# Second adaLN shift weighted and added over K by VectorE, with one TensorE sum over partitions

**Profile.** The page is one execution under the profiler, slowest core; times in us unless marked ns, Lnnn a source line. Parts: engine busy times, 40 slices in busy tenths (PEclk is TensorE's granted clock), DMA queues, the critical chain, the costliest instruction groups (busy, mean ns, idle before and its releaser), DMA issues.

```text
span 432.9 us, 7325 instructions; the slowest of 8 cores (430.4 to 432.9 us)
## 1 busy us (share of the span) xinstructions
PE 408.9 (94%) x2988; PEld 369.6 (85%) x2988; DVE 194.7 (45%) x452; ACT 143.0 (33%) x316; POOL 7.4 (2%) x15
## 2 busy tenths in 40 slices
PE   0599999999999999999999999999999999999993
PEld 0278787867767879999999999969999999999993
DVE  3444456999568453685523143474332332310002
ACT  2235466666344235502462420345110110111111
POOL 1000000000000001000040000000000000000000
PEclk9999999999999999999999999999999999999998
DMA  7998999923845557674665477799998778678201
GB/s 181 297 314 246 298 328 335 320 69 128 253 151 181 195 146 263 226 243 156 207 223 195 134 254 241 233 333 304 319 335 266 270 274 260 222 250 257 94 2 56
DMA packets 15874, 98.00 MB, mean 226 GB/s; under 512 B 2016, under 2 KB 2400, under 8 KB 5600
## 3 DMA queue, kind: packets, MB, share of 16 engines
q1 hardware_dynamic: 15840, 97.53, 69.3%
HBM read 96.34 MB, written 1.18 MB: 225 GB/s over the span
## 4 chain that ended last, share of the span: by engine, by line
PE 83%; DMA 6%; DVE 5%; ACT 2%; SPq 1%; issue 1%; DVEq 0%; ACTq 0%
PE p_products L1434 53%; PE p_products L1358 12%; DMA sb_raw_weights<-w_ada 6%; PE p_products L1287 3%; PE p_products L1399 2%; PE p L1240 2%; PE p L1383 1%; PE p L1266 1%; PE p L1551 1%; PE p_products L1346 1%; PE p L1253 1%; PE p L1346 1%; PE p L1583 1%; DVE sb_squares L753 1%; PE p L1372 1%
## 5 line engine op out<-in xcount | busy, mean ns | idle before, releaser
L1434 PE MATMUL p_products<-sb_middle,sb_raw_weights 128*128 128x148 f32 x1216 | 158.3, 289 | 0.0
L1434 PEld LDWEIGHTS p_products<-sb_middle,sb_raw_weights 128*128 128x128 f32 x1216 | 154.7, 189 | 1.2 <-issue 0.8
L1358 PE MATMUL p_products<-sb_weight_halves,sb_h_prefix_halves 128*128 128x512 f32 x288 | 69.3, 396 | 0.0
L1358 PEld LDWEIGHTS p_products<-sb_weight_halves,sb_h_prefix_halves 128*128 128x128 f32 x288 | 53.4, 188 | 15.1 <-issue 4.3
L1434 PE MATMUL p_products<-sb_hidden,sb_raw_weights 128*128 128x148 f32 x352 | 44.5, 289 | 0.0
L1434 PEld LDWEIGHTS p_products<-sb_hidden,sb_raw_weights 128*128 128x128 f32 x352 | 44.4, 190 | 0.0
L696 ACT ACTIVATE sb_gate_with_history<-p_products 128x296 f32<-128x296 f32 x11 | 4.6, 417 | 50.7 <-PE p_products L1434 47.7
L1195 DVE TENSOR_SCALAR sb_gate_with_history<-sb_gate_with_history,sb_constants 128x8 f32<-128x8 f32 x11 | 2.5, 231 | 41.1 <-ACT sb_gate_with_history L696 41.1
L1287 PE MATMUL p_products<-sb_middle,sb_raw_weights 128*128 128x149 f32 x128 | 20.1, 316 | 0.0
L1287 PEld LDWEIGHTS p_products<-sb_middle,sb_raw_weights 128*128 128x128 f32 x128 | 18.6, 208 | 0.1
L1434 PE MATMUL p_products<-sb_merged,sb_raw_weights 128*128 128x148 f32 x128 | 16.3, 289 | 0.0
(11 more groups left out here) (268 smaller groups left out, 497.0 us busy)
## 6 DMA issues: line engine op xcount, KB each, us to landing
sb_raw_weights<-w_main SPq DMA_DIRECT2D x48, 1024.0 KB, 6.6
sb_raw_weights<-w_ada SPq DMA_DIRECT2D x24, 1024.0 KB, 13.6
sb_raw_weights<-w_down SPq DMA_DIRECT2D x8, 1024.0 KB, 5.5
sb_raw_weights<-w_main SPq DMA_DIRECT2D x8, 512.0 KB, 15.0
sb_x_prefix<-x_prefix SPq DMA_DIRECT2D x7, 512.0 KB, 15.5
sb_raw_weights<-w_down SPq DMA_DIRECT2D x4, 768.0 KB, 4.7
sb_x_own<-x_own SPq DMA_DIRECT2D x1, 592.0 KB, 6.8
y<-sb_y_out SPq DMA_DIRECT2D x2, 296.0 KB, 2.1
```

The costliest lines, as they stand in the source:

```text
L1358: last = pe.matmul(zi(j) if part else zf(j), hp[:, j % 2, a, k, :], halves[:, k // 2, b, at:at + HW], start=(q == 0 and k == 0), stop=(q = ...
L1434: last = pe.matmul(pz[:, bank, i * T:(i + 1) * T], unit(m)[:, at:at + P], moving[:, k0 + k, :], start=start, stop=stop, skip_group_check=n ...
```

**Starting point.**

| | before |
|---|---|
| time, median of 3 | 434.29 us |
| the profiled execution's own time | 434.68 us |
| its span on the slowest core | 432.9 us |
| spans of the 8 cores | 430.4 to 432.9 us |
| TensorE busy | 408.9 us, 94% |
| VectorE busy | 194.7 us, 45% |
| ScalarE busy | 143.0 us, 33% |
| HBM read over the span | 96.34 MB, 225 GB/s for the core with its writes |
| the chain that ended last | TensorE 83%, DMA 6%, VectorE 5%, ScalarE 2% |

**Reference program.**

```python
cs = jax.nn.silu(c)
ada = cs @ w_ada[l] + b_ada[l]                       # K = 1024, 6 * 1024 columns
sh1, sc1, gt1, sh2, sc2, gt2 = jnp.split(ada[:, None, :], 6, axis=-1)
h = rmsnorm(x, g_pre_mix[l]) * (1.0 + sc1) + sh1
m, S, cb = token_mixer(h, ...)
x = x + gt1 * rmsnorm(m, g_post_mix[l])
h = rmsnorm(x, g_pre_ffn[l]) * (1.0 + sc2) + sh2
ff, fb = conv_ffn(h, ...)
x = x + gt2 * rmsnorm(ff, g_post_ffn[l])
```

**Change tried.** TensorE no longer multiplies units 16 to 19. Their loads move from before the gate products to places behind units 15 to 18 of the main weights. VectorE weights each unit by the conditioning and adds it into two running sums of 128 x 1024 (one for each conditioning vector), in 16 steps spread over `steps[17]` to `steps[21]`, four steps for a unit; the slot of a unit is held until its four steps are done. After product 24 TensorE sums the running sums over partitions in four matmuls, and after product 26 it makes the columns that used to be made after product 6.

```diff
-ADA_SHIFT2 = {PRE - 2: (16, 17), PRE - 1: (18, 19)}
-ADA_LATE = {N_UP - 1: (20, 21, 22, 23)}
+ADA_LATE = {15: (16,), 16: (17,), 17: (18,), 18: (19,), N_UP - 1: (20, 21, 22, 23)}
+SHIFT2_STEPS = {17: (0, 3), 18: (3, 6), 19: (6, 9), 20: (9, 13), 21: (13, 16)}
...
-    [("ada", a) for a in range(KD, 2 * KD + KD // 2)]
+    [("ada", a) for a in range(KD, 2 * KD)]
 for _m in range(SPLIT, N_UNITS):
     LOADS += [("main", _m)] + [("ada", _a) for _n, _product in enumerate(PRODUCTS) if _product[0] == _m
                                for _a in ADA_LATE.get(_n, ())]
...
+        shift2_sums = sb(mix, "shift2_sums", [P, 2, 1024])
...
                         was, v = LOADS[n - RAW_SLOTS]
-                        if was == "ada":
-                            hold("ada_mm", v + 1)
+                        if was == "ada" and 2 * KD <= v < 2 * KD + 4:
+                            hold("shift2_steps", 4 * (v - 2 * KD) + 4)
+                        elif was == "ada":
+                            hold("ada_mm", v + 1 if v < 2 * KD else v - 2)
...
-                steps[5] += [own_logf, shift2_ready]
+                def shift2_sum(first, end):
+
+                    for step in range(first, end):
+                        k, c = divmod(step, 2)
+                        n = LOAD_OF["ada", 2 * KD + k // 2]
+                        w, sums = raw[:, n % RAW_SLOTS, k % 2 * 1024:(k % 2 + 1) * 1024], shift2_sums[:, c]
+                        if k % 2 == 0 and c == 0:
+                            dve.wait_ge(sem(f"raw_in{n % RAW_SLOTS}"), 16 * landings(n))
+                        if k == 0:
+                            dve.tensor_scalar(sums, w, silu_c[:, k, c:c + 1], None, ALU.mult).then_inc(sem("shift2_steps"), 1)
+                        else:
+                            dve.wait_ge(sem("shift2_steps"), step - 1)
+                            dve.scalar_tensor_tensor(sums, w, silu_c[:, k, c:c + 1], sums, ALU.mult, ALU.add) \
+                                .then_inc(sem("shift2_steps"), 1)
+
+                steps[5] += [own_logf]
+                for n, (first, end) in SHIFT2_STEPS.items():
+                    steps[n] += [lambda first=first, end=end: shift2_sum(first, end)]
+                steps[25] += [lambda: keep_ada_rows(2)]
+                steps[27] += [shift2_ready]
...
+                def shift2_rows():
+
+                    pe.wait_ge(sem("sum_rows"), 2)
+                    pe.wait_ge(sem("shift2_steps"), 16)
+                    pe.wait_ge(sem("o_rstd"), 1)
+                    for j in range(4):
+                        last = pe.matmul(p6[COND * j:COND * (j + 1), :], sum_rows[:, j // 2, :],
+                                         shift2_sums[:, j // 2, j % 2 * 512:(j % 2 + 1) * 512], start=True, stop=True)
                     last.then_inc(sem("ada_mm"), 1)
...
-                    for a in ADA_SHIFT2.get(j, ()):
-                        ada_of_section(a)
...
-                steps[6] += [lambda: section_columns(2)]
+                steps[24] += [shift2_rows]
+                steps[26] += [lambda: section_columns(2)]
```

More of the change, by code:

```diff
@@ L170, in build @@
         M_bias = sb(top, "middle", [P, KD, T + 1])
+        sum_rows = sb(top, "sum_rows", [P, 2, COND])
         M, bias_column = M_bias[:, :, 0:T], M_bias[:, :, T]
@@ L397, in _ @@
                 pool.memset(silu_c[:, :, :], 0.0).then_inc(sem("silu_zero"), 1)
+                link(pool.memset(sum_rows[:, :, :], 0.0))
+                pool.memset(sum_rows[:, 0, 0:1], 1.0).then_inc(sem("sum_rows"), 1)
+                pool.memset(sum_rows[:, 1, 1:2], 1.0).then_inc(sem("sum_rows"), 1)
                 pool.wait_ge(sem("const_in"), 16)
@@ L789, in keep_ada_rows @@
                 def keep_ada_rows(r):
-                    dve.wait_ge(sem("ada_mm"), (0, 16, 20, 24)[r])
+                    dve.wait_ge(sem("ada_mm"), (0, 16, 17, 21)[r])
                     if r >= 2:
@@ L913, in _ @@
                 kd_of(PRE - 1)
-                keep_ada_rows(2)
                 dve.wait_ge(sem("s_mm"), PRE)
@@ L1244, in ada_of_section @@
                 def ada_of_section(a):
-                    n, (r, u) = LOAD_OF["ada", a], divmod(a - 2 * KD, KD // 2)
+                    n, u = LOAD_OF["ada", a], a - 2 * KD - KD // 2
                     pe.wait_ge(sem(f"raw_in{n % RAW_SLOTS}"), 16 * landings(n))
                     if u == 0:
-                        pe.wait_ge(sem("ada_rows"), r + 1)
-                        if r == 1:
-                            pe.wait_ge(sem("o_rstd"), 1)
+                        pe.wait_ge(sem("ada_rows"), 2)
                     for j in range(4):
@@ L1254, in ada_of_section @@
                                          raw[:, n % RAW_SLOTS, j * 512:(j + 1) * 512], start=(u == 0), stop=(u == KD // 2 - 1))
+                    last.then_inc(sem("ada_mm"), 1)
+                def shift2_rows():
[5 more added lines that the diff above has]
+                                         shift2_sums[:, j // 2, j % 2 * 512:(j % 2 + 1) * 512], start=True, stop=True)
                     last.then_inc(sem("ada_mm"), 1)
@@ L1303, in section_columns @@
                     pe.wait_ge(sem("ada_rows"), r)
-                    if r == 2:
-                        pe.wait_ge(sem("ms_read"), PRE + 1)
-                    else:
+                    if r == 3:
                         pe.wait_ge(sem("readout"), 1)
@@ L1534, in diagonal @@
                     pe.wait_ge(sem("silu"), 2)
-                    pe.wait_ge(sem("ada_read"), 2)
+                    pe.wait_ge(sem("ms_read"), PRE + 1)
                     for hd in range(H):
@@ L1626, in mixer_squares @@
                     if not last_pair:
-                        pe.wait_ge(sem("o_rstd"), 1)
+                        pe.wait_ge(sem("ada_read"), 2)
                         pe.wait_ge(sem("mixer_summed"), 3)
```

**Estimate beforehand.** TensorE was taken to bound the kernel where the change acts; 434.3 - 2.8 + 9.5 + 3.5 + 0.4 gave some 445 us, or 446 with the slow restart; forecast 445.3 us, range 440.5 to 449.5.

**Outcome.** Slower: a run takes 6.5% more time than it did.

| | before | after |
|---|---|---|
| time, median | 434.29 us (434.13 to 434.71) | 462.60 us (461.61 to 462.92) |
| ratio, 95% interval | | 1.0648 (1.0636 to 1.0661) |
| the profiled execution's own time | 434.68 us | 462.92 us |
| its span on the slowest core | 432.9 us | 461.1 us |
| spans of the 8 cores | 430.4 to 432.9 us | 453.0 to 461.1 us |

The account below looks back on a forecast made before the run.

Parts of the forecast that it names:

- the slow restart of TensorE: TensorE after standing still: it may run slowly, as its first 16 records took 1.98 us against 1.00 later; given 1 us.
- what the late loads cost after product 24: Up products behind product 24: the prediction's sum held no term for late loads there.
- TensorE saves 2.8 us: TensorE's chain: eight adaLN unit products, 3.7 us, go and four matmuls, about 0.93 us, come back; 2.8 us gained.
- TensorE waits 9.5 us for unit 19: Ahead of product 19: unit 19's load waits for VectorE's fourth step behind product 18's gate; TensorE stands still about 9.5 us.
- It waits 3.5 us for unit 21: Ahead of product 21: unit 21's load waits for the eighth step behind product 19's gate; about 3.5 us more.
- 0.4 us are lost to the last steps and the readout: VectorE's last steps and the readout behind them: perhaps 0.4 us lost.

**Why the prediction was wrong.**

The main cause of the 28.3 us is a slot that is given back late. Weights come in units of 1 MB into seven slots, in a fixed order. Main unit 19, the weights of product 19, goes into the slot that adaLN unit 16 (a part of the weights of the second shift) holds until the fourth of VectorE's 16 steps is done; that step stood behind VectorE's part of product 18, so the load could not even be issued before product 18, the one just ahead, had ended. With the 16 steps moved to earlier products, behind VectorE's other work for each, and nothing else changed, the kernel took 430.45 us, against 433.96 for the kernel before in the same runs (ratio 0.9919, interval 0.9901 to 0.9937). The direction and this cause were forecast; the size, 445.3 us with a range to 449.5, was not. Two terms of the sum failed: the slow restart of TensorE, put at 1 us, and what the late loads cost after product 24, put at nothing.

Point by point, on the slowest core, against the kernel with the steps moved (spans 461.1 and 428.2 us, 32.9 us apart; 1.9 of them lie ahead of product 4):

- **TensorE saves 2.8 us** (two pieces of 1.85 us go, 0.93 come back). The sum over partitions took 0.99 us. With the waits out of the way the kernel gained 3.5 us, with an interval of 2.7 to 4.3.
- **TensorE waits 9.5 us for unit 19.** Held: 8.3 to 11.4 us on the eight cores. The step took 1.3 us and the load 7.95 on the slowest core, where 1.2 and 6 were taken.
- **It waits 3.5 us for unit 21, and 0.4 us are lost to the last steps and the readout.** 0.94 us for unit 21 and 1.6 us for unit 23: 2.5 in all where 3.9 were taken. The first came out small in part by luck: the load took 5.1 us where 6 were taken, and the last readouts of product 19, at half clock, kept TensorE busy for 3.4 us instead of 1.8 while VectorE came to the step that frees the slot. With 34 matmuls put into the wait for unit 19, after which product 19 ran at full clock on seven of eight cores, the wait for unit 21 was 2.5 to 4.4 us.
- **The slow restart costs 1 us.** This step failed. The granted clock fell to 0.50 in the wait and stayed there to the end of product 19 and its readouts: from the start of product 19 to the end of product 20 it took 21.2 us instead of 12.6, 8.6 us more. The forecast priced it from 16 short records at the kernel's start, a stretch of 2 us, and not from how long the clock was low. On the three cores on which the 34 inserted matmuls covered the whole wait, product 19 with its readouts took 8.5 us instead of 16.2 to 16.6, and the cores ended at 439.9, 444.3 and 446.5 us, where they had ended at 453.2, 453.0 and 454.8 (their later waits differ too).
- **Nothing is lost after product 24.** This step failed as well: the term was left out of the sum without a reason. The first up products, 34 and 35, waited 5.3 us longer for their weights (5.8 against 0.5) and restarted at half clock again, 3.0 us (11.3 against 8.3); on seven of the eight cores they waited 4.3 to 5.9 us, on one 0.7. With the steps moved to earlier products both are gone, so the late steps cause them. How they do is read from the trace and not tested by itself: the loads behind unit 19, and again those behind units 21 and 23, were held with these, the DMA engines moved 70 GB/s from 226 to 256 us and 317 GB/s from 276 to 316 us, and a unit landed in 17 us where it took 5.6 to 8.3 in the kernel before.

11.4 + 8.6 + 2.5 + 5.3 + 3.0 is 30.8 us; with the 1.9 ahead of product 4 that is the difference of the two spans but for 0.2.

The other candidates are ruled out as causes of the loss. VectorE's 18 us of added work is all in the kernel that took 430.45 us, and with 14 of the 16 steps cut to 8 columns TensorE still waited 7.2 to 9.8 us for unit 19. The four moved loads are in that fast kernel too, in the same order.

The Trainium skill says of such stops (TensorE: Matmul & The Clock Gate, "HAM oscillation — how this bites in real kernels") that a wait for DMA between bursts of matmuls throttles TensorE, so that the next burst starts at the lower clock. The trace agrees: 1.00 ahead of the wait, 0.50 behind it.

**What to carry to other kernels.**

When work moves to an engine with room, ask what it holds while it waits its turn: here each unit kept a slot of a ring, and the load that needs the slot is found by counting seven places on in the list of loads. Let the last reader finish a whole load time, plus what that load queues behind, before the first user. And price a wait of several microseconds on TensorE at more than its length: here, after waits of 4.0 to 11.4 us, the clock fell and cost some 7 to 8 us more, and on seven of the eight cores of the changed kernel weights were late again at the next place where they are wanted early.

**What the runs showed of the hardware that was not expected.**

- The price of the half clock did not follow the length of the wait. Product 19 with its readouts took 15.2 to 16.6 us on the eight cores after waits of 4.0 to 6.0 us (with only the fourth step moved), and 16.6 us after one of 11.4, against 8.5 at full clock; TensorE was busy throughout (13.32 of 13.40 us). With matmuls inserted into the wait, it took 15.2 us on the core left with 1.6 us of wait behind them; on two cores with 2.2 and 2.7 us left the clock was 1.00 in product 19. What decides between them is open.
- The first load after the pause, 1 MB with nothing moving ahead of it (0 GB/s from 228 to 231.5 us on the slowest core), took 4.8 us on cores 1, 2, 5 and 6 and 6.8 to 7.95 us on cores 0, 3, 4 and 7. The Trainium skill (HBM Reference, "Specifications (TRN2)") has two cores share the bandwidth of one HBM domain. Four quick and four slow cores would fit that, but no run here put one core of a pair alone, so it stays open.
